# The opening of the front stage: two weight columns multiplied as each k is split, the gate weights moved to the seventh column

## The edit

The weights of column 1 are loaded in `startup` into a place of their own and split by GpSimd at the start of `front`. In the loop over the pieces, TensorE multiplies columns 0 and 1 with a piece as soon as that piece is split (in the last block column 1 follows four pieces behind), and turns pieces three ahead. VectorE evacuates k = 1, 4 and 7 of each block in one instruction, ScalarE the other five in two, and the engine that did not evacuate rounds the high part. The squares of a block and its scaling come at other places in the lists. The gate weights are no longer loaded in eight pieces at the start of `front` and summed after column 1 of block 0. GpSimd loads them, through two buffers, once VectorE's table of B is made (`b_made`), and TensorE sums two pieces after each block of column 6. The gate's trip to device memory is left out; its value in SBUF is used later, as before.

```diff
@@ -284,7 +284,7 @@
...
-        m.wg = [m.arena[:, (2 * KC + k) * D:(2 * KC + k + 1) * D] for k in range(KC)]
+        m.raw1 = m.arena[:, 2 * KC * D:2 * KC * D + D].rearrange("p (k n) -> p k n", k=KC)
...
-        m.wg_in = m.sem("mod_wg_in")
+        m.raw1_in = m.sem("p1_second_w_in")
...
@@ -331,6 +331,7 @@
...
                 for k in range(KC):
                     sp.dma_start(wr[k], wv[0, k][:, 0:2 * D]).then_inc(w_in[k], 16)
+                sp.dma_start(m.raw1, a["ev_w_in"][0].rearrange("(k p) n -> p k n", p=P)[:, :, P:2 * P]).then_inc(m.raw1_in, 16)
                 sp.wait_ge(w_in[KC - 3], 16)
                 sp.dma_start(xring[:, 4:8, :], xv[1]).then_inc(m.x_in[1], 16)
                 sp.wait_ge(x_turned, KC)
...
+GATE_AT = 6
...
@@ -581,16 +585,16 @@
...
         gate_sums, grows = [ps_gate[:], ps_k[:].rearrange("p g c -> p (g c)")], junk
-        grow = m.gcol[0:KC, CH:2 * CH].rearrange("p c q h -> p (c q h)")
+        wg = [reg[:, 2080:3104], m.spare[:, D:2 * D]]
+        wg_in, wg_used, b_made = [m.sem(f"gate_w_in{j}") for j in range(2)], m.sem("gate_w_used"), m.sem("s5_b_made")
         pair_ready = m.sem("s5_pair_ready")
...
@@ -616,23 +620,23 @@
...
-        by_vector = lambda e: e % 2 == 1 or KC <= e < 3 * KC
+        by_vector = lambda e: e % KC in (1, 4, 7)
+        made_by_vector = lambda e: sum(by_vector(x) for x in range(e + 1))
+        evacuated = lambda e: (by_dve, made_by_vector(e)) if by_vector(e) else (by_act, e + 1 - made_by_vector(e))
...
                 def weights(n):
                     for h, k in enumerate(HALVES):
-                        sp.wait_ge(w_lo, 2 * n - 1 + h)
+                        if n > 2:
+                            sp.wait_ge(w_lo, 2 * n - 1 + h)
                         sp.dma_start(raw[:, k], w_cols[:, k, column(n):column(n) + P]).then_inc(w_in[h], 16)
...
-                weights(1)
-                for k in range(KC):
-                    sp.dma_start(m.wg[k], wv[0, k][:, 2 * D:]).then_inc(m.wg_in, 16)
                 for j in range(4):
                     sp.dma_start(xt[3][j], xv[3, :, j]).then_inc(m.x_in[3], 16)
+                weights(2)
                 sp.dma_start(dcol[:], a["s5_d"].rearrange("o (g r) -> r (o g)", r=GP), allow_slow_non_contiguous=True).then_inc(d_in, 16)
-                weights(2)
                 sp.wait_ge(turned, KC * (NB - 1))
...
@@ -642,13 +646,9 @@
...
                     weights(n)
-                    if n == 5:
-                        sp.wait_ge(gate_copied, 1)
-                        sp.dma_start(m.gate_d[0].rearrange("(j p) -> j p", p=P), grow).then_inc(m.gate_out, 16)
...
@@ -666,11 +666,15 @@
...
+                    if (b, k) == (2, 0):
+
+                        act.wait_ge(w_lo, 4)
+                    if by_vector(e):
+                        act.wait_ge(*evacuated(e))
+                        nc.scalar.copy(m.hT[b][:, 0, k, :], f[e % 2]).then_inc(hi_act, 1)
+                        return
                     if b:
...
-                    if (b, k) == (2, 0):
-
-                        act.wait_ge(gate_summed, 1)
...
-                    last.then_inc(evacuated, 1)
-                    if not by_vector(e):
-                        act.wait_ge(evacuated, e + 1)
-                        nc.scalar.copy(m.hT[b][:, 0, k, :], f[e % 2]).then_inc(hi_act, 1)
+                    last.then_inc(by_act, 1)
...
                 def hi(n):
-                    if n >= 2:
-                        act.wait_ge(g_done, unit(n - 2, NB - 1) + 1)
+                    act.wait_ge(g_done, unit(n - 2, NB - 1) + 1)
                     for h, k in enumerate(HALVES):
-                        act.wait_ge(w_in[h], 16 * (n + 1))
+                        act.wait_ge(w_in[h], 16 * n)
                         nc.scalar.copy(whl[n % 2][:, 0, k], raw[:, k]).then_inc(w_hi, 1)
...
@@ -770,19 +763,20 @@
...
-                for k in range(KC):
-                    evacuate_and_next(0, k)
-                hi(1)
                 for b in range(NB):
-                    for h in range(2):
-                        if b + 1 < NB:
-                            for k in range(4 * h, 4 * h + 4):
-                                evacuate_and_next(b + 1, k)
-                        if (h, b) == (0, NB - 1):
-                            gate_as_rows()
-                        if (h, b) == (1, NB - 1):
-                            hi(2)
-                        out(h, b)
+                    since = 2 if b == 0 else 0
+                    for k in range(KC):
+                        evacuate(b, k)
+                        if b + 1 < NB and since <= k < since + 4:
+                            square(b + 1, k - since)
+                            if k == since + 3:
+                                root(b + 1)
+                        if b and k == 3:
+                            for n in range(2):
+                                out(n, b - 1)
+                hi(2)
+                for n in range(2):
+                    out(n, NB - 1)
...
-                    if n == 2:
-                        act.wait_ge(gate_turned, 1)
-                        nc.scalar.copy(grow, ps_gate[0:KC, P:2 * P]).then_inc(gate_copied, 1)
+                    if n == GATE_AT + 1:
+                        act.wait_ge(gate_summed, 1)
+                        gate_as_rows()
...
@@ -807,6 +801,12 @@
...
                 tt = nc.gpsimd.tensor_tensor
+                pool.wait_ge(m.raw1_in, 16)
+                for h, k in enumerate(HALVES):
+                    nc.gpsimd.tensor_copy(whl[1][:, 0, k], m.raw1[:, k]).then_inc(w_hi, 1)
+                    pool.wait_ge(w_hi, 2 + h + 1)
+                    tt(whl[1][:, 1, k], m.raw1[:, k], whl[1][:, 0, k].bitcast(F32), ALU.subtract).then_inc(w_lo, 1)
+                pool.wait_ge(w_lo, 4)
...
+                pool.wait_ge(bc_turned, 8)
+                pool.wait_ge(b_made, 1)
+                for k in range(KC):
+                    if k >= 2:
+                        pool.wait_ge(wg_used, k - 1)
+                    pool.dma_start(wg[k % 2], wv[0, k][:, 2 * D:]).then_inc(wg_in[k % 2], 16)
+                pool.wait_ge(gate_summed, 1)
                 pool.wait_ge(small_stored, 16)
...
@@ -880,14 +887,27 @@
                         last = ts(xt[b][j], xt[b][j], stat[:, 3, b, j:j + 1], None, ALU.mult)
                     last.then_inc(scaled, 1)
 
+                def evacuate(b, k):
+
+                    e = KC * b + k
+                    if b:
+                        v.wait_ge(turned, e - KC + 1)
+                    if e >= 2:
+                        v.wait_ge(split, e - 1)
+                    src = pt[e % 2][:].rearrange("p a b -> p (a b)") if b else t.turned[:, k]
+                    by_half = lambda x: x.rearrange("p (h n) -> p h n", h=2)
+                    nc.vector.scalar_tensor_tensor(out=by_half(f[e % 2]), in0=by_half(src), scalar=m.moda[:, 0, k:k + 1],
+                                                   in1=m.shift[:, 2 * b:2 * b + 2, k:k + 1].broadcast_to([P, 2, BT // 2]),
+                                                   op0=ALU.mult, op1=ALU.add).then_inc(by_dve, 1)
+
                 def parts(b, k):
                     e = KC * b + k
-                    v.wait_ge(evacuated, e + 1)
-                    if by_vector(e):
+                    if not by_vector(e):
+                        v.wait_ge(*evacuated(e))
                         nc.vector.tensor_copy(m.hT[b][:, 0, k, :], f[e % 2]).then_inc(hi_done, 1)
-                        v.wait_ge(hi_done, sum(by_vector(x) for x in range(e + 1)))
+                        v.wait_ge(hi_done, e + 1 - made_by_vector(e))
                     else:
-                        v.wait_ge(hi_act, sum(not by_vector(x) for x in range(e + 1)))
+                        v.wait_ge(hi_act, made_by_vector(e))
                     tt(m.hT[b][:, 1, k, :], f[e % 2], m.hT[b][:, 0, k, :].bitcast(F32), ALU.subtract).then_inc(split, 1)
 
                 def lo(n):
...
@@ -935,6 +954,7 @@
                     L(tt(t.btx[:], t.btx[:], s0, ALU.add))
                     L(tt(t.bty[:], wre, t.bty[:], ALU.mult))
                     L(tt(t.bty[:], t.bty[:], s1, ALU.subtract))
+                    v.sem_inc(b_made, 1)
 
                 def natural(i):
...
@@ -957,28 +977,21 @@
                     tt(k_, tmp, k_, ALU.subtract).then_inc(nat_ready, 1)
                     v.wait_ge(nat_ready, 2 * i + 2)
 
-                def parts_and_next(b, k):
+                for e in range(KC * NB):
+                    b, k = divmod(e, KC)
+                    if e + 1 < KC * NB and by_vector(e + 1):
+                        evacuate(*divmod(e + 1, KC))
                     parts(b, k)
-                    if b + 1 < NB and k == 5:
+                    if b + 1 < NB and k == (5 if b == 0 else 3):
                         scales(b + 1)
-
-                for k in range(KC):
-                    parts_and_next(0, k)
-                lo(1)
-                for b in range(NB):
-                    if b == 2:
```

(74 more changed lines are left out.)

## The program it belongs to

```python
def reference(x, c, ...):
    h = x.astype(F32)
    for layer in range(DEPTH):
        shift, scale, gate = adaln(c, ada_w[layer], ada_b[layer])
        hn = rmsnorm(h, norm_g[layer]) * (1.0 + scale) + shift
        ...
        y = s5_mlstm_layer(hn, ev_w_in[e], ...)
        h = h + gate * y

def s5_mlstm_layer(hn, w_in, ...):
    proj = hn @ w_in.astype(F32)
    s5_u, s5_z, m_in, m_z = jnp.split(proj, ...)
```

## Baseline

| what | value |
| --- | --- |
| device time, median of 3 runs | 1189.29 us (1187.62 to 1192.12) |
| span of the profiled execution, slowest core | 1182.5 us |
| spans of the 8 cores | 1176.3 to 1182.5 us |
| mean granted TensorE clock, die 0 and die 1 | 0.939 and 0.936 |
| PE busy over the span | 1031.8 us (87%) |
| DVE, ACT, POOL busy | 776.2, 474.8, 382.9 us |
| 50 to 70 us: PE, DVE, ACT busy; clock | 5.80, 11.81, 15.90 us; 0.50 |
| 70 to 105 us: PE, DVE, ACT busy; clock | 35.00, 21.81, 24.71 us; 0.93 |
| 105 to 120 us: PE busy; clock | 12.43 of 15 us; 0.89 |
| 132 to 200 us: PE busy; clock | 68.00 us; 1.00 |

### Its profile

One profiled execution on the slowest core, in us unless ns is written; L12 is line 12 of the kernel. 1 busy time (PEld: TensorE's weight loads), 2 busy tenths in 40 slices (PEclk: granted clock), 3 DMA queues, 4 the chain that ended last, 5 costly groups with the idle time before them and its releaser, 6 DMA issues. The chain is left out here.

```text
span 1182.5 us, 16405 instructions; the slowest of 8 cores (1176.3 to 1182.5 us)
## 1 busy us (share of the span) xinstructions
PE 1031.8 (87%) x5757; PEld 830.1 (70%) x5757; DVE 776.2 (66%) x1483; ACT 474.8 (40%) x979; POOL 382.9 (32%) x549
## 2 busy tenths in 40 slices
PE   1669999999998999999998579888789889699867
PEld 0347888788887777777775478777678777597746
DVE  5766467656863888777787587466527668438474
ACT  3376451232222222333232446345334463643562
POOL 0310010446545787777775310111101100111130
PEclk9779999999998999999999698999989989799889
DMA  6880524354444656565657385699716424243102
GB/s 223 299 258 32 127 77 131 104 153 136 134 151 155 161 177 176 158 178 162 177 150 227 99 263 173 165 261 259 165 38 164 129 87 147 79 126 97 26 21 87
DMA packets 187026, 175.32 MB, mean 148 GB/s; under 512 B 58248, under 2 KB 151808, under 8 KB 185792
## 3 DMA queue, kind: packets, MB, share of 16 engines
q1 hardware_dynamic: 146112, 117.48, 35.7%
q10 hardware_dynamic: 36288, 39.35, 9.8%
q0 software_dynamic: 4544, 17.44, 5.7%
HBM read 132.73 MB, written 41.51 MB: 147 GB/s over the span
## 5 line engine op out<-in xcount | busy, mean ns | idle before, releaser
L1013 PE MATMUL pg<-hT,w_hl 128*128 128x512 f32 (+1 forms) x384 | 150.4, 392 | 7.8 <-DVE hT L891 4.2
L1015 PE MATMUL pg<-hT,w_hl 128*128 128x512 f32 (+1 forms) x384 | 145.4, 379 | 0.0
L1014 PE MATMUL pg<-hT,w_hl 128*128 128x512 f32 (+1 forms) x384 | 145.1, 378 | 0.0
L1126 PE MATMUL p_bank<-hT,w_hl 128*128 128x512 f32 x256 | 104.9, 410 | 3.0 <-PEq L621 3.0
L1127 PE MATMUL p_bank<-hT,w_hl 128*128 128x512 f32 x256 | 101.5, 396 | 0.0
L1128 PE MATMUL p_bank<-hT,w_hl 128*128 128x512 f32 x256 | 100.6, 393 | 0.0
L1687 DVE TENSOR_TENSOR slab_parts<-slab_raw,slab_parts 128x1024 fp32r<-128x1024 f32 (+1 forms) x80 | 75.0, 966 | 35.6 <-ACT slab_parts L1680 35.3
L1742 POOL DMA_DIRECT2D ada_and_rows<-in_ada_w x64 | 33.3, 525 | 196.0 <-DVE ada_and_rows L1750 144.0
L1013 PEld LDWEIGHTS pg<-hT,w_hl 128*128 128x128 f32 x384 | 73.8, 192 | 23.4 <-issue 8.2
L896 DVE TENSOR_TENSOR w_hl<-w_raw,w_hl 128x512 fp32r<-128x512 f32 x48 | 37.0, 791 | 79.4 <-ACT w_hl L691 79.1
L1015 PEld LDWEIGHTS pg<-hT,w_hl 128*128 128x128 f32 x384 | 73.5, 192 | 10.8
(11 more groups left out here) (585 smaller groups left out, 2570.4 us busy)
## 6 DMA issues: line engine op xcount, KB each, us to landing
w_raw<-in_ev_w_in SPq DMA_DIRECT2D x50, 256.0 KB, 3.6
ada_and_rows<-in_ada_w POOLq DMA_DIRECT2D x64, 192.0 KB, 6.2
arena<-in_ada_w SPq DMA_DIRECT2D x8, 1024.0 KB, 23.3
u_d<-stage ACTq DMA_DIRECT2D x32, 256.0 KB, 2.5
s5w_d<-gate_sums ACTq DMA_DIRECT2D x32, 256.0 KB, 3.0
s_region<-u_d SPq DMA_DIRECT2D x64, 128.0 KB
s_wt<-s5w_d SPq DMA_DIRECT2D x32, 256.0 KB
m_d<-m_blk ACTq DMA_DIRECT2D x32, 256.0 KB, 4.5
```

What stands on the lines that cost most here:

```text
L1013: nc.tensor.matmul(out, w[:, 0, k, :], x[:, 0, k, :], start=(k == 0), stop=False)
L1014: nc.tensor.matmul(out, w[:, 0, k, :], x[:, 1, k, :], start=False, stop=False)
L1015: last = nc.tensor.matmul(out, w[:, 1, k, :], x[:, 0, k, :], start=False, stop=(k == KC - 1))
L1126: nc.tensor.matmul(out, w(0, k), x(0, k), start=(k == 0), stop=False)
```

## On the chip

Slower: a run takes 0.96% more time than it did.

| | before | after |
| --- | --- | --- |
| device time, median of 6 runs | 1191.11 us (1187.62 to 1193.96) | 1202.75 us (1198.7 to 1258.48) |
| ratio | 1 | 1.0096, interval 1.0058 to 1.0134 |
| profiled execution, span of the slowest core | 1182.5 us (core 4) | 1197.9 us (core 6) |

In some executions of any of these kernels the cores of one die show a lower granted clock and take longer (here the one of 1258.48 us, at 0.87 to 0.90), and the ratios of this document leave such executions out.

A forecast was written before the change was run, and what follows sets the result against it. TensorE was taken to bound the stage; -13.5 (opening) + 8 (load wait) + 3.4 (sums) + 2 (clock) - 2.5 (hidden wait) = -2.6 us gave 1186.7 us, range 1179 to 1195.

The forecast's parts named there:

- The opening would end at about 120 us, 13.5 us gained: In the front's opening, column 1 would end at about 120 us instead of about 133.6, a gain of 13.5 us.
- TensorE would wait about 8 us for the first gate weights: At column 6, TensorE would stand still about 8 us, as gate weights load only after VectorE's last B table instruction.
- The sums would cost 3.4 us again, and the clock some 2 us: At column 6, TensorE would pay 3.4 us again for the gate's sums and some 2 us for the fallen clock.
- A wait of 2.5 us for low weights would be hidden: Near 205 us, TensorE's wait of 2.5 us for low weights would be hidden by the stall at column 6.
- The sum: Over the whole kernel: -13.5 + 8 + 3.4 + 2 - 2.5 = -2.6 us, giving 1186.7 us.
- 1198 us to a slower kernel: Split pieces pace the opening, 17.5 us a block; each gate load pair stalls TensorE 3 us more; slower's chance 0.16.

## Afterwards

### Why the prediction was wrong

I forecast 1186.7 us, almost no change, and the kernel took 1202.75 us. The main cause of the slower time is the gate's new place: from the first block of column 6 to the end of column 9 TensorE lost 26.2 us, against a gain of 13.1 us in the opening. About 14 us of it are the loads of the gate weights (the wait, the clock that falls in it, sums one by one), the rest the sums at half their old pace and the copies of the gate's rows. With the gate left out altogether the new opening ran in 1178.15 us; with the gate alone moved and the old opening the kernel took 1213.34 us, and the front lost 25.9 us over the same columns.

- **The opening would end at about 120 us, 13.5 us gained.** Right in the mechanism, and near in the number partly by luck. The copy of column 1's last block came at 120.5 us instead of 131.7, and by column 6 the lead was 13.1 us. Of these, 1.9 us were an earlier start of the front, which leaves 11.2; in three further executions with the same opening (the gate left out, or its loads left out) the lead less the difference in start was 9.4 to 10.3 us. On core 6 TensorE waited 4.6 us for the scaled rows of block 1, where before on core 4 it had waited 10.0, and between 72 and 110 us it was busy 36.4 of 38 us.
- **TensorE would wait about 8 us for the first gate weights.** Right: the loads are issued only after VectorE's B tables, and the wait was 7.3 to 12.0 us over the cores, with a median near 8. The Trainium skill, page "DMA: Bandwidth & Descriptors", section "Anatomy of one DMA — SWDGE (gpsimd) path", gives about 2.0 us plus the bytes over 436e3 (in us) for such a load, and so some 3.2 us for 512 KB, an estimate. The trace disagrees here: with two of them in flight at a time, the loads landed after 3.8 to 10.3 us.
- **The sums would cost 3.4 us again, and the clock some 2 us.** This is the step that failed. 3.4 us was the price of 32 records with all weights in SBUF, when four column groups of the array work at a time (0.107 us each). Moved, only two pieces have a buffer: in pairs they ran at half that pace, and where the second weights came late one at a time, at a quarter. On core 1 the four pairs took 5.4 us (at a granted clock of 0.51, right after the wait), 1.8, 3.9 and 1.8 us: 12.9 us where I had 5.4 with the clock. Two kernels that sum data already in SBUF isolate the pace from the loads: in pairs the front lost 11.2 us, in one go 5.9 us, and of these the stretch with the sums 8.3 and 3.7 us. The Trainium skill, page "TensorEngine Tiling (Array Packing)", section "Theoretical Speedup", gives a tiling factor of 4 where a dimension is 32 or less; the trace agrees, 0.107 against 0.43 us a record, with 0.214 us where two groups had work. In this kernel a piece's group follows from its number (k % 4), so two pieces fill two groups; whether the two halves of a piece could go to different groups was not tried.
- **A wait of 2.5 us for low weights would be hidden.** It was, but I left out what came in its place. The copies of the gate's rows (4.7 us of ScalarE), which had run beside the opening, now stand before the gate's columns: TensorE waits 1.6 us for them after column 8, runs the gate's columns for 2.0 us, and on core 6 does the first 3.7 us of column 9 at a mean granted clock of 0.54. So columns 7 to 9 did not give back 2.5 us; the kernel that summed in one go without loads still lost some 2.5 us besides its 3.4 us of sums. No run parts the rows from the clock in these 2.5 us.
- **The sum.** 8 + 3.4 + 2 - 2.5 made 10.9 us; 26.2 us were measured. Of the 15.3 us between, 7.5 are the sums with their clock, by core 1 (12.9 less 5.4). About 5 are the rows and columns of the gate (2.5 us lost where 2.5 were to come back). The rest, by the traces and not by a run of its own, is the later waits for single loads (1.2 us on core 1) and cores whose first load came later (four of the eight waited 8.2 to 12.0 us). The loads as a whole (wait, clock, one-by-one sums) were worth 14.1 us: with them left out and the pairs kept, the loss was 11.2 us.

I gave 1198 us to a slower kernel in which split pieces come at 17.5 us a block in the opening and every pair of loads stalls TensorE for 3 us more. The time came near that, but by another way. The copies of column 1 came every 13.4 us a block (15.4 before). Of the later pairs of sums on core 1 the third alone waited for its weights (1.2 us, and 3.9 us of sums instead of 1.8); the second cost the front 2.1 us on every core, as much as a pair cost with the loads left out.

### What to carry to other kernels

A piece of work that is moved costs what it costs at its new place: count how many of its operands are in SBUF at a time there, since small matmuls that fill a quarter of the array are cheap only while all four column groups have work (0.107 us a record, against 0.214 and 0.43). At its old place the gate cost the front 3.4 us, as much as its sums take, and the loads and the row copies ran beside other work; at the new one, after a block of a stage that TensorE bounds, the loads, the sums and the rows were all paid, 25.9 us, with the clock on top of the wait. When two changes come together, follow one event per block through both traces: here that split a loss of 12 us into a gain of 13 and a loss of about 25 before any experiment.

### What the runs showed of the hardware that was not expected

A load of 512 KB from GpSimd's queue landed after 4.8 us on one core and 9.0 us on another at nearly the same moment of the same program (issued at 170.6 and 170.1 us), and the later loads of core 6 after 3.8 to 6.9 us. The gate's columns, 16 records with one moving column each and a weight load of 128 columns before each, started 0.11 us apart at full clock, before and after (on core 6 after, the next product began 1.86 us after the first). That is the pace of the records with 512 moving columns that ran in four column groups, 0.107 us.
